# x loaded transposed with v as the first unit, alpha's weight parts stacked in one stationary tile, in a hybrid decoder block

## The diff under test

x is also given transposed (`x_t`), and loaded in pieces of 256 KB that alternate with quarters of the first weight unit. ACT and DVE split gmix times the unnormed x straight from it. The first units are now v's, on the unnormed x; the norm is applied per token as the scale of v's gelu. The sums of squares come from ACT squares, a DVE reduction and five small fp32 matmuls on PE behind the third unit. Behind them DVE scales the transposed x by the inverse norm, and ACT and DVE split it again while the last block of v runs. Alpha's unit comes after v: its 128-column stationary tiles hold the rounded weights in columns 0 to 15, POOL's low part in 16 to 31, and the rounded weights again in 32 to 47 and 64 to 79, and two matmuls a row block replace three. In the heads the up projection is one fp32r product over 80 stacked rows.

```diff
-            for t in range(TT):
-                sp.dma_start(xa[:, t, :], x[t * P:(t + 1) * P, :]).then_inc(x_in[t], 16)
             unit = Count()
-            for u in range(3):
-                n = unit.next()
-                if u == 2:
-                    sp.wait_ge(low_done, n - 2)
-                sp.dma_start(raw[:, u % 2, :], weights[u]).then_inc(raw_in[u % 2], 16)
+            unit.next()
+            for k in range(4):
+                cols = slice(k * BW, (k + 1) * BW)
+                sp.dma_start(xt[:, k, :], x_t[:, k, :]).then_inc(xt_in[k], 16)
+                sp.dma_start(raw[:, 0, cols], weights[0, :, cols]).then_inc(piece_in[k] if k < 3 else raw_in[0], 16)
+            unit.next()
+            sp.dma_start(raw[:, 1, :], weights[1]).then_inc(raw_in[1], 16)
+            for g in range(1, 4):
+                sp.dma_start(xt[:, 4 * g:4 * g + 4, :], x_t[:, 4 * g:4 * g + 4, :]).then_inc(xt_in[3 + g], 16)
+            sp.wait_ge(low_done, unit.next() - 2)
+            sp.dma_start(raw[:, 0, :], weights[2]).then_inc(raw_in[0], 16)
...
+                low_part(0)
+            low_part(1)
+            pool.wait_ge(high_done, unit.next())
+            halves = [tile[:, 0, :].rearrange("p (k c) -> p k c", c=P) for tile in (raw, high)]
+            nc.gpsimd.tensor_tensor(halves[1][:, :, RANK:2 * RANK], halves[0][:, :, 0:RANK],
+                                    halves[1][:, :, 0:RANK].bitcast(F32), ALU.subtract).then_inc(low_done, 1)
...
+            def high_input(*ks):
+
+                for k in ks:
+                    nc.scalar.activation(x_high[:, :, k, :], by_tile(xt[:, k, :]), ACT.Copy,
+                                         scale=gmix[:, k:k + 1]).then_inc(xh_done, 1)
+
+            act.wait_ge(const_made, 1)
+            load_sqrt()
+            act.wait_ge(small_in, 16)
             unit.next()
-            act.wait_ge(raw_in[0], slot_in[0].next(16))
+            for k in range(4):
+                act.wait_ge(xt_in[k], 16)
+                high_input(k)
+                if k < 3:
+                    act.wait_ge(piece_in[k], 16)
+                else:
+                    act.wait_ge(raw_in[0], slot_in[0].next(16))
+                first_high_part(k)
             slot = 1
-            first_high_part(0)
-            first_high_part(1)
-            high_turned(by_gmix, 2, 3)
-            first_high_part(2)
-            first_high_part(3)
-            high_turned(by_gmix, *range(4, 8))
             high_part(first=True)
-            high_turned(by_gmix, *range(8, KT))
+            for g in range(1, 4):
+                act.wait_ge(xt_in[3 + g], 16)
+                high_input(*range(4 * g, 4 * g + 4))
...
+            high_part()
+            for g in range(4):
+                nc.scalar.activation(xt_squares[:, 4 * g:4 * g + 4, :], xt[:, 4 * g:4 * g + 4, :],
+                                     ACT.Square).then_inc(mix_squared, 1)
+            high_part()
...
+            act.wait_ge(mix_summed, 1)
+            nc.scalar.activation(norm_root[:], bank[5][:, 0:TT], ACT.Sqrt, bias=norm_ms[:, 0:1], scale=1.0 / D)
+            nc.scalar.activation(inv_row, bank[4][:], ACT.Sqrt, bias=norm_ms[:, 0:1],
+                                 scale=1.0 / D).then_inc(mix_rooted, 1)
+            act.wait_ge(mix_ready, 1)
+            done.next(4)
+            v_block(0)
+            high_part()
...
+            act.wait_ge(const_in, 16 * N_CONST)
+            for kg in range(4):
+                done.next()
+                if kg < 3:
+                    high_part()
+                    act.wait_ge(unit_done, done.now())
+                else:
+                    v_block(NB - 1)
+                act.wait_ge(xt_scaled, kg + 1)
+                high_input(*range(4 * kg, 4 * kg + 4))
+            high_part()
+            act.wait_ge(unit_done, AT["gates"]["unit"])
+            nc.scalar.activation(alow_t[0:STACK, :], bank[2][0:STACK, :], ACT.Copy).then_inc(alow_rounded, 1)
+            high_part()
...
-                act.dma_start(wup_stage[0:RANK, :], w_up[:, some(h * DK, DK)]).then_inc(wup_staged, 16)
+                act.dma_start(wup_raw[0:STACK, :], w_up[:, some(h * DK, DK)]).then_inc(wup_staged, 16)
                 high_part()
                 done.next()
+                act.wait_ge(wup_staged, stages.next(16))
+                nc.scalar.activation(wup_stage[0:STACK, :], wup_raw[0:STACK, :], ACT.Copy).then_inc(wup_rounded, 1)
 
                 act.wait_ge(z_done, head)
...
+            then(nc.vector.memset(ones, 1.0))
+
+            def low_input(*ks):
+
+                for k in ks:
+                    dve.wait_ge(xh_done, xh.next())
+                    nc.vector.scalar_tensor_tensor(
+                        out=x_low[:, :, k, :], in0=by_tile(xt[:, k, :]), scalar=gmix[:, k:k + 1],
+                        in1=x_high[:, :, k, :].bitcast(F32), op0=ALU.mult, op1=ALU.subtract).then_inc(xl_done, 1)
+
+            low_input(*range(KT))
+            dve.wait_ge(mix_squared, 4)
+            nc.vector.tensor_reduce(square_sums[:], xt_squares[:].rearrange("p k t -> p t k"), AX_X,
+                                    ALU.add).then_inc(sums_made, 1)
+            dve.wait_ge(mix_rooted, 1)
+            nc.vector.reciprocal(norm_inv[:], norm_root[:]).then_inc(mix_ready, 1)
+            then(nc.vector.reciprocal(inv_row, inv_row))
+            for g in range(4):
+                quarter = xt[:, 4 * g:4 * g + 4, :]
+                nc.vector.tensor_tensor(quarter, quarter, inv_row.unsqueeze(1).to_broadcast([P, 4, T]),
+                                        ALU.mult).then_inc(xt_scaled, 1)
...
+            low_input(*range(12))
+            v_statistics(NB - 1)
+            low_input(*range(12, KT))
...
+            dve.wait_ge(alow_rounded, 1)
+            rest = slice(4 * RANK, STACK)
+            nc.vector.tensor_tensor(alow_t[rest, :], bank[2][rest, :], alow_t[rest, :].bitcast(F32),
+                                    ALU.subtract).then_inc(evac[2], 1)
...
+                dve.wait_ge(wup_rounded, head)
+                rest = slice(2 * RANK, 3 * RANK)
+                nc.vector.tensor_tensor(wup_stage[rest, :], wup_raw[rest, :], wup_stage[rest, :].bitcast(F32),
+                                        ALU.subtract).then_inc(wup_ready, 1)
...
-            pe.wait_ge(const_made, 1)
-            turned_column(0, 0, normed_before=0, in_pieces=True)
-
-
-            with repeat(pe, NB, (unit, 4), *banks(1)):
+            def first_unit():
+
+                nonlocal slot
+                unit.next()
+                for k in range(4):
+                    pe.wait_ge(xl_done, k + 1)
+                    if k < 3:
+                        pe.wait_ge(first_low, k + 1)
+                    else:
+                        pe.wait_ge(low_done, 1)
+                    w = slice(k * BW, (k + 1) * BW)
+                    for t in range(TT):
+                        if k == 0:
+                            pe.wait_ge(evac[t], free[t].next())
+                        nc.tensor.matmul(bank[t][:], x_high[:, t, k, :], high[:, slot, w], start=(k == 0), stop=False)
+                        nc.tensor.matmul(bank[t][:], x_high[:, t, k, :], low[:, slot, w], start=False, stop=False)
+                        ins = nc.tensor.matmul(bank[t][:], x_low[:, t, k, :], high[:, slot, w], start=False, stop=False)
+                ins.then_inc(unit_done, 1)
+                slot ^= 1
+
+            first_unit()
+            block_unit(1, refill=0)
+            block_unit(2, refill=0)
+            pe.wait_ge(sums_made, 1)
+            for t in range(TT):
+                nc.tensor.matmul(bank[5][:, t:t + 1], square_sums[:, t * P:(t + 1) * P], ones[:, 0:1], start=True,
+                                 stop=True)
+            nc.tensor.matmul(bank[4][:], ones, square_sums[:], start=True, stop=True).then_inc(mix_summed, 1)
+            block_unit(3, refill=0)
+            with repeat(pe, NB - 1, (unit, 4), *banks(1)):
                 for kg in range(4):
                     block_unit(kg)
+            pe.wait_ge(const_made, 1)
+            weights_ready()
+            pe.wait_ge(evac[2], free[2].next())
+            for k in range(KT):
+                pe.wait_ge(xl_done, KT + k + 1)
+                w = slice(k * P, k * P + STACK)
+                nc.tensor.matmul(bank[2][0:STACK, :], high[:, slot, w], x_high[:, :, k, :], start=(k == 0), stop=False)
+                ins = nc.tensor.matmul(bank[2][0:STACK, :], high[:, slot, w], x_low[:, :, k, :], start=False,
+                                       stop=(k == KT - 1))
+            ins.then_inc(unit_done, 1)
+            slot ^= 1
...
-                pe.wait_ge(wup_staged, stages.next(16))
+                pe.wait_ge(wup_ready, head)
                 for dt in range(DT):
-                    ins = nc.tensor.matmul(bank[6 + dt][:], wup_stage[0:RANK, dt * P:(dt + 1) * P],
-                                           alow_t[0:RANK, :], start=True, stop=True)
```

(160 more changed lines are left out.)

8 lines of the change are left out of this document (3 added, 5 removed).

## The program it belongs to

```python
h = rmsnorm(x, g_mix)                      # x is 512 tokens x 2048, float32
a_u, a_v, b_q, b_k, b_v, b_r, b_alow, gate_a, gate_b = split_columns(h @ w_in)   # b_alow has 16 columns
y_a = spatial_gating(gelu(a_u), gelu(a_v), w_s, b_s, ln_v_g, ln_v_b) @ w_branch_a
log_a = log_sigmoid(b_alow @ w_alpha_up + b_alpha) / 16       # 16 -> 4 heads x 256
y_b = gla_branch(b_q, b_k, b_v, b_r, log_a) @ w_branch_b      # four heads, chunks of 64
x = x + (sigmoid(gate_a) * y_a + sigmoid(gate_b) * y_b) @ w_out
h2 = rmsnorm(x, g_ffn)
x = x + peer(h2, w_query, sub_keys, expert_u, expert_v)       # top 16 of 16384 experts, 8 heads
return rmsnorm(x, g_final)
```

## The kernel as it stood

| | |
|---|---|
| time, median of 3 runs | 4258.41 us (4257.59, 4258.41, 7075.73) |
| profiled execution | 4255.8 us, span 4254.1 us |
| PE busy | 4220.4 us (99% of the span), 20393 matmuls |
| DVE, ACT, POOL busy | 1906.8, 1414.3, 2357.9 us |
| chain that ended last | PE 98%, DVE 1%, ACT 1% |
| PE idle in the first 1200 us, by releaser | x scaled by DVE 13.2 us (3 times), issue 1.0, alow_t on ACT 0.7, low on POOL 0.6 |
| granted clock, 0 to 20 us and later | 1.00 |
| gmix (8 KB): issued, and time until it landed | 1.14 us, 4.7 us |
| x (four loads of 1 MB): last one landed | 13.28 us |
| DMA rate while x and the first weights come in | 400 to 428 GB/s |

### Its profile

The page is one execution under the profiler, slowest core; times in us unless marked ns, Lnnn a source line. Parts: engine busy times, 40 slices in busy tenths (PEclk is TensorE's granted clock), DMA queues, the critical chain, the costliest instruction groups (busy, mean ns, idle before and its releaser), DMA issues.

```text
span 4254.1 us, 53141 instructions
## 1 busy us (share of the span) xinstructions
PE 4220.4 (99%) x20393; PEld 3660.4 (86%) x20393; DVE 1906.8 (45%) x2504; ACT 1414.3 (33%) x1776; POOL 2357.9 (55%) x705
## 2 busy tenths in 40 slices
PE   8999999999999999999999999999999999999998
PEld 7888888877877888878999999999998888888887
DVE  2010035111112011128866666666635666667665
ACT  4222222232233122232245555555522222222223
POOL 3444443333333434433466666666667777777774
PEclk9999999999999999999999999999999999999999
DMA  4233322222223333222348888888887888888883
GB/s 168 99 112 122 121 99 89 99 79 79 89 87 131 121 114 112 108 89 89 117 150 298 312 320 312 321 312 321 311 299 306 324 319 314 334 314 320 319 325 128
DMA packets 201755, 859.76 MB, mean 202 GB/s; under 512 B 16784, under 2 KB 98768, under 8 KB 111312
## 3 DMA queue, kind: packets, MB, share of 16 engines
q1 hardware_dynamic: 62928, 458.26, 29.6%
q0 software_dynamic: 36864, 268.45, 16.0%
q10 hardware_dynamic: 101888, 132.23, 8.6%
HBM read 795.96 MB, written 62.91 MB: 202 GB/s over the span
## 4 chain that ended last, share of the span: by engine, by line
PE 98%; DVE 1%; ACT 1%; POOL 0%; DMA 0%; issue 0%; SPq 0%; ACTq 0%; DVEq 0%; POOLq 0%
PE bank L1628 17%; PE bank L1630 17%; PE bank L1629 17%; PE bank L1652 8%; PE twin L1652 8%; PE bank L1920 4%; PE bank L1922 4%; PE bank L1918 4%; PE twin L1918 4%; PE twin L1920 4%; PE twin L1922 4%; PE twin L1889 1%; PE twin L1628 1%; PE twin L1629 1%; PE twin L1630 1%; PE wide L1804 0%
## 5 line engine op out<-in xcount | busy, mean ns | idle before, releaser
L467 POOL TENSOR_TENSOR low<-raw,high 128x2048 fp32r<-128x2048 f32 x432 | 2003.2, 4637 | 1774.0 <-ACT high L551 1773.4
L551 ACT ACTIVATE high<-raw 128x2048 fp32r<-128x2048 f32 x432 | 828.5, 1918 | 2339.3 <-PE bank L1630 1177.8
L1628 PE MATMUL bank<-x_high,high 128*128 128x384 f32 (+1 forms) x3680 | 1322.4, 359 | 2.0 <-POOL low L467 2.0
L1629 PE MATMUL bank<-x_low,high 128*128 128x384 f32 (+1 forms) x3680 | 1319.3, 359 | 0.0
L1630 PE MATMUL bank<-x_high,low 128*128 128x384 f32 (+1 forms) x3680 | 1319.3, 359 | 0.0
L1628 PEld LDWEIGHTS bank<-x_high,high 128*128 128x128 f32 x3680 | 691.0, 188 | 66.4 <-issue 3.4
L1630 PEld LDWEIGHTS bank<-x_high,low 128*128 128x128 f32 x3680 | 690.8, 188 | 64.0
L1629 PEld LDWEIGHTS bank<-x_low,high 128*128 128x128 f32 x3680 | 690.9, 188 | 62.5
L1504 DVE SCALAR_TENSOR_TENSOR fetched<-fetched,wide 128x2048 f32<-128x2048 f32 x128 | 289.8, 2276 | 44.5 <-DMA fetched<-expert_u,slot_i 44.5
L1918 PE MATMUL twin<-high,a_high 128*128 128x512 f32 x768 | 298.9, 389 | 0.0
L1922 PE MATMUL bank<-high,a_low 128*128 128x512 f32 x768 | 298.8, 389 | 0.0
(11 more groups left out here) (224 smaller groups left out, 4768.4 us busy)
## 6 DMA issues: line engine op xcount, KB each, us to landing
raw<-weights SPq DMA_DIRECT2D x433, 1024.0 KB, 4.8
act_dram<-act_out ACTq DMA_DIRECT2D x128, 192.0 KB, 3.8
retrieved_dram<-stage ACTq DMA_DIRECT2D x48, 512.0 KB, 5.1
act_in<-act_dram ACTq DMA_DIRECT2D x32, 768.0 KB, 7.8
gates_in<-retrieved_dram ACTq DMA_DIRECT2D x32, 768.0 KB, 9.2
gates_dram<-sgu_act ACTq DMA_DIRECT2D x32, 256.0 KB, 2.0
gate_in<-gates_dram ACTq DMA_DIRECT2D x32, 256.0 KB, 2.6
xa<-x SPq DMA_DIRECT2D x4, 1024.0 KB, 8.0
```

The costliest lines, as they stand in the source:

```text
L467: nc.gpsimd.tensor_tensor(low[:, slot, :], raw[:, slot, :], high[:, slot, :].bitcast(F32), ALU.subtract).then_inc(low_done, 1)
L551: nc.scalar.activation(high[:, slot, :], raw[:, slot, :], ACT.Copy).then_inc(high_done, 1)
L1628: nc.tensor.matmul(o, high[:, slot, w], x_high[:, 0:tiles, k, :], start=(k == 0), stop=False)
L1629: nc.tensor.matmul(o, high[:, slot, w], x_low[:, 0:tiles, k, :], start=False, stop=False)
```

## Measured

The edit cost 0.63% of the run time.

The changed kernel takes 4284.59 us (median of 4 runs, 4282.91 to 4285.24), the kernel before 4258.0 us: ratio 1.0063, 95% interval 1.0051 to 1.0075. It is 26.6 us slower. One run of the kernel before took 7075.73 us, far outside the others; the ratio is that of fast runs. The forecast was 4238 us. The profiled execution has a span of 4283.5 us.

The account below looks back on a forecast made before the run. PE, 99% busy, was taken to bound the kernel nearly everywhere. Start 26.7 us ahead, minus 12.0 given back, plus 6 in the heads: net 20.7 us, near 4238 us, range 4229 to 4250.

Parts of the forecast that it names:

- the heads: Attention heads: two fp32r matmuls at 0.46 us replace the 1.98 us fp32 up projection, saving 1.5 us a head, 6 in all.
- The start: Kernel start: v's unit begins at about 8.5 us; with 3.2 us for slow first matmuls, v is 26.7 us ahead.
- The first v matmul: Kernel start: v can run at about 8.5 us, after gmix at 5.8 us, a split of x, and quarters of high and low.
- The first twelve matmuls: Kernel start: first matmuls again at 0.43 us instead of 0.227 for about 3 us, worth 3.2 us.
- What is given back before the gates: Between v's start and the gates: alpha's unit, square sums and a PE wait take back 12.0 us.
- alpha's unit: Behind v: 32 matmuls of 0.227 us, 7.2 us given back.
- the square sums: Behind the third unit: cost PE about 2 us, with the squares ready before PE asks at about 44 us.
- the wait for the gates' first low part: After alpha's unit: low is there some 10 us after v's end, so PE waits 2.8 us.
- The strongest rival: Weight preparation: doubled splitting of x and the strided reduction delay it over 20 us, giving about 4265 us; called unlikely.

## Review

### Why the prediction was wrong

**The main cause.** The new kernel is slower because in each of the four attention heads PE waits 6.9 to 8.2 us, 31.5 us in all, for the stacked up-projection weights to be rounded on ScalarE and corrected on VectorE, and then runs a further stretch at a granted clock of 0.50, 1.2 instead of 2.4 GHz. With the rounding put ahead of the making of `high` in ScalarE's order, and nothing else changed, the kernel took 4243.1 us instead of 4284.6: the placement costs 41.5 us. Of this 30.4 us are the waits themselves. The other 11 us fit the low clock: behind the four waits the matmuls start 0.43 us apart instead of 0.23, which adds 2.4, 1.3, 2.4 and 2.0 us (in the first head twelve matmuls from 762.29 to 767.41 us), and each pair of up projections takes 1.02 instead of some 0.47 us.

**The step that failed: the heads.** The prediction counted for them the two fp32r products in place of fp32 ones, 1.5 us saved a head, 6 us in all, and no wait. That size was nearly right: with the up projection alone put back to fp32 the kernel took 4248.0 us, 4.9 us more than with the fp32r one placed early. What was left out, and so put at nothing, is the new chain ahead of it: rounding on ScalarE, subtraction on VectorE, and PE's wait for both. Its parts stood in the diff. Two things make it long:

- *What `high_part` waits for.* The making of `high`, which stands ahead of the rounding in ScalarE's order, waits for the end of the very unit that PE runs ahead of the up projection, because it refills the slot that the unit frees. Everything behind it in ScalarE's queue is late by construction. With the subtraction freed of VectorE's hold-up and the order left as it was, 16.7 us of waits remained.
- *A small VectorE instruction is not short beside GpSimd.* The subtraction of 16x256 numbers took 4.51 us in every head, and 0.42 us with GpSimd idle or, beside GpSimd's low part, with one operand in PSUM. The latter change alone gave 4269.7 us, 14.9 us less. The kernel before already showed VectorE waiting for GpSimd: of these products both operands are in SBUF (duration in ns: least, median, most; then two of them in time, the second where GpSimd is idle):

```profile
L1207 DVE TENSOR_TENSOR xa<-sgu_sum,sgu_act x16: 3292/4597/4717, 575.8 to 751.2; 128x512 f32 x16
...
575.81 3.29 DVE L1207 TENSOR_TENSOR xa<-sgu_sum,sgu_act 128x512 f32 x1 [2.33 <-ACT sgu_act L682]
...
591.35 1.23 DVE L1195 TENSOR_TENSOR vstage<-xa,lng 128x1024 f32 x1
```

All sixteen products of 128x512 lie beside a low part of GpSimd and take up to 4.7 us; a product twice their size takes 1.23 us where GpSimd is idle. The first three of these sixteen end at 579.10, 590.74 and 602.62 us, each 0.54 or 0.55 us after a low part (578.56, 590.19, 602.07). The prediction used none of this. (That an operand in PSUM avoids it, the kernel before does not show: its additions with one operand in PSUM, 0.69 us each, all ran while GpSimd was idle. The run of 4269.7 us shows it.) The Trainium skill, page "SBUF — State Buffer", section "SBUF: two separate sides", states that a VectorE instruction with two SBUF inputs and a GpSimd instruction that reads SBUF share a pair of ports; whichever starts first has it for the whole instruction, and the other blocks. This case's traces agree, with 0.42 against 3.20 to 4.63 us.

**The start came out near the forecast, in part by luck.** The first v matmul was forecast at 8.5 us and ran at 7.49. The forecast had the chain begin when gmix landed, at 5.8 us. In the changed kernel gmix was there at 3.78, and the chain that set the time began with the first quarter of the weights at 5.35 us:

```profile
3.78 0.72 ACT L625 ACTIVATE x_high<-xt,gmix 128x512 fp32r<-128x512 f32 x1 [0.78 <-DMA gmix<-g_mix]
5.35 0.63 ACT L619 ACTIVATE high<-raw 128x512 fp32r<-128x512 f32 x1 [0.84 <-DMA raw<-weights]
...
6.13 1.26 POOL L496 TENSOR_TENSOR low<-raw,high 128x512 fp32r<-128x512 f32 x1 [3.15 <-ACT high L619]
```

The first twelve matmuls started 0.43 us apart, which cost about 2.5 us. The forecast said 3.2, but about 3 us at 0.43 in place of 0.227, as it had it, come to only 1.4. The granted clock reads 1.00 in that stretch, as it does for the slow first matmuls of the kernel before, so why they are slow stays open. v is ahead by 38.35 - 7.49 - 2.5 = 28.4 us (forecast 26.7).

**What is given back before the gates was too small.** Forecast 12.0 us. The gates' first matmul is at 203.50 us instead of 212.58, 9.1 us ahead, and the low clock behind it takes another 1.7: 7.4 us ahead, so 21 us were given back. Two rows of the changed kernel, the reduction and the gates' first matmul, and then the terms:

```profile
32.17 14.78 DVE L1224 TENSOR_REDUCE sgu_sum<-xt_squares 128x512 f32<-128x8192 f32 x1 [4.58 <-ACT xt_squares L662]
...
203.50 0.49 PE L1713 MATMUL bank<-x_high,high 128*128 128x512 f32 x1 [2.27 <-POOL low L486]
```

- alpha's unit, 32 matmuls: 7.5 us (forecast 7.2);
- the square sums: forecast 2 us, measured 8.9 (from 43.18 to 54.16 us PE does, beside the sums, nine matmuls of 0.227 us). The forecast had the reduction of 8192 elements ready before PE asked at 44 us; it took 14.78 us at a step of 2 KB and was ready at 46.95. PE waited 3.8 us, spent 2.6 us on the sums and then ran for 4.5 us at 1.2 GHz, which cost 2.5;
- the wait for the gates' first low part: forecast 2.8 us, measured 2.3 and 1.7 of low clock.

These are 20.4 us; the remaining 0.6 us or so lies in single late matmuls, at 13 and 32 us among others.

The Trainium skill, page "Vector Engine (DVE) Microarchitecture Reference", section "5.2 Measured stream behaviour on trn2", gives, for a two-source program, about 1.73 ns an element where one source hops 4 KiB at every element and 1.05 where all is contiguous. The traces come near it for a reduction with one source: 1.80 ns with the step of 2 KB and 1.06 without.

**The strongest rival** was stated as splitting x twice and the strided reduction holding up the preparation of weights, 4265 us. In the first 60 us one low part on GpSimd was held up by VectorE's splitting, for 2.5 us (it ends at 32.09 us), and that cost PE some 0.2 us. The reduction held up PE itself, through the sums: 6.9 us more than forecast, a part of the miss and not its main cause.

**The sum, mended.** Ahead at the gates 7.4 us, in the heads 4.9 to 6 for the products: 12 to 13 us, against 15.2 measured (4258.3 - 4243.1) with the weights prepared early. The two profiled executions are 12.6 us apart (spans of 4254.1 and 4241.5 us), so the sum accounts for them; the rest is no more than what executions of one kernel differ by, 4255.5 to 4259.3 us for the kernel before. The changed kernel loses 41.5 us on top. The range of 4229 to 4250 us would have held the kernel without the misplaced chain, not the one that was timed.

### What to carry to other kernels

When a product of operands that are already there gets operands that other engines must prepare, price it by the preparation's place in each in-order queue: name the semaphore that the instruction ahead of it waits for, and when that fires. Where GpSimd works half the time on tiles in SBUF, count an element-wise VectorE instruction with two SBUF inputs as one that can last as long as GpSimd's, however small it is; one operand in PSUM, or a place where GpSimd is idle, avoids that. A wait of PE of a few microseconds is also paid behind it, at half clock.

### What the runs showed of the hardware

- The hold-up works in both directions. In the changed kernel VectorE splits x in seven instructions with two SBUF inputs each from 22.87 us on for 4.72 us, and GpSimd's low part that starts at 25.00 us takes 7.09 us instead of 4.6; it ends 4.50 us after VectorE's series (27.59 us), about what it takes undisturbed.

```profile
22.87 4.72 DVE L1218 SCALAR_TENSOR_TENSOR x_low<-xt,gmix,x_high 128x512 fp32r<-128x512 f32 x7
25.00 7.09 POOL L486 TENSOR_TENSOR low<-raw,high 128x2048 fp32r<-128x2048 f32 x1 [5.25 <-ACT high L579]
```

- ScalarE is slowed by a step in its writes: a pass of 128x2048 squares written 64 bytes apart took 3.88 us instead of 1.91, so a transposing write by ScalarE is no cheap way to make VectorE's reads dense.
- After PE stood for 2.3 to 8.2 us in the changed kernel, the granted clock was 0.50 to 0.59 for 4 to 7 us; after the wait of 1.1 us that was left with the rounding put early, it was 1.00.
